# Attention's stores of the mix columns: from GpSimd's DMA queue to SyncE's, in the order of the plan

**Trace summary.** How to read it: one execution, slowest core, us unless ns; L and a number is a source line. 1 busy time by engine, 2 the same in 40 slices (tenths; PEclk the granted TensorE clock), 3 DMA queues, 4 the chain that set the end, 5 groups by cost and what they waited for, 6 DMA issues and landing times. The chain is left out here.

```text
span 3987.7 us, 46527 instructions
## 1 busy us (share of the span) xinstructions
PE 3504.5 (88%) x16732; PEld 2789.2 (70%) x16732; DVE 2282.0 (57%) x4283; ACT 1768.4 (44%) x2980; POOL 176.0 (4%) x310
## 2 busy tenths in 40 slices
PE   8589688899895798877799699599999989999998
PEld 3478466677684676655677488488888868888886
DVE  1431488877882667777666377355445455455445
ACT  0321378778662787878766533221121131121121
POOL 0000011110110100000000000000000000000000
PEclk9699899899895898989899899799999999999999
DMA  8323433222335431111010244411111141111111
GB/s 296 116 90 108 108 102 99 90 91 68 101 107 162 124 89 57 49 42 42 27 33 29 84 143 148 163 43 42 63 42 42 53 156 51 57 42 42 63 42 53
DMA packets 263839, 334.77 MB, mean 84 GB/s; under 512 B 22562, under 2 KB 195778, under 8 KB 263124
## 3 DMA queue, kind: packets, MB, share of 16 engines
q1 hardware_dynamic: 239716, 250.74, 20.0%
q0 software_dynamic: 23952, 81.86, 5.9%
HBM read 242.64 MB, written 89.87 MB: 83 GB/s over the span
## 5 line engine op out<-in xcount | busy, mean ns | idle before, releaser
L1575 PE MATMUL p<-m_h_hi,w_hi 128*128 128x512 f32 x1024 | 401.5, 392 | 47.9 <-DVE m_h_lo L1504 35.5
L1488 DVE TENSOR_TENSOR total<-p,total 128x1024 f32<-128x1024 f32 x256 | 313.0, 1223 | 204.4 <-PE p L1590 202.6
L1590 PE MATMUL p<-w_hi,a_hi 128*128 128x512 f32 x1024 | 401.1, 392 | 17.0 <-DVE w_lo L1462 8.8
L1575 PE MATMUL p<-m_h_lo,w_hi 128*128 128x512 f32 x1024 | 400.7, 391 | 0.0
L1575 PE MATMUL p<-m_h_hi,w_lo 128*128 128x512 f32 x1024 | 400.5, 391 | 0.0
L1590 PE MATMUL p<-w_lo,a_hi 128*128 128x512 f32 x1024 | 400.5, 391 | 0.0
L1590 PE MATMUL p<-w_hi,a_lo 128*128 128x512 f32 x1024 | 400.1, 391 | 0.0
L841 DVE SCALAR_TENSOR_TENSOR rank<-spare,iw,rank 128x1024 f32<-128x1024 f32 (+5 forms) x330 | 332.0, 1021 | 70.0 <-ACT spare L770 64.7
L1472 DVE SCALAR_TENSOR_TENSOR sqr<-p,relu 128x512 f32<-128x512 f32 x128 | 88.5, 691 | 470.2 <-ACT relu L1392 470.2
L770 ACT ACTIVATE spare<-isps 128x1024 f32<-128x1024 f32 (+5 forms) x352 | 280.3, 813 | 116.7 <-PE isps L738 81.9
L738 PE MATMUL isps<-ki,iq_hi 128*128 128x512 f32 (+3 forms) x608 | 238.9, 394 | 91.1 <-ACT spare L770 68.0
(11 more groups left out here) (240 smaller groups left out, 7173.7 us busy)
## 6 DMA issues: line engine op xcount, KB each, us to landing
w_raw<-in_w_ff SPq DMA_DIRECT2D x64, 1024.0 KB, 6.2
ada_w<-in_w_ada SPq DMA_DIRECT2D x12, 2048.0 KB, 9.1
q_hi<-dram_proj_hi SPq DMA_DIRECT2D x128, 128.0 KB, 3.0
q_lo<-dram_proj_lo SPq DMA_DIRECT2D x128, 128.0 KB, 3.1
iq_hi<-dram_proj_hi SPq DMA_DIRECT2D x224, 64.0 KB, 2.5
iq_lo<-dram_proj_lo SPq DMA_DIRECT2D x224, 64.0 KB, 2.5
dram_proj_hi<-r_ev_hi POOLq DMA_DIRECT2D x52, 256.0 KB, 3.1
dram_proj_lo<-r_ev_lo POOLq DMA_DIRECT2D x52, 256.0 KB, 3.6
```

The costliest lines, as they stand in the source:

```text
L1488: nc.vector.tensor_tensor(total[:, t, :], p2[:, t % 2, :], total[:, t, :], ALU.add).then_inc(s_t, 1)
L1575: mm = nc.tensor.matmul(p1[:, u, :], a[:, k, f * P:(f + 1) * P], b[:, k, g * GT:(g + 1) * GT], start=i == 0, stop=i == 3 * KT - 1)
L1590: mm = nc.tensor.matmul(p2[:, t % 2, d * GT:(d + 1) * GT], a[:, slot, f, t * P:(t + 1) * P], b[:, f, d * GT:(d + 1) * GT], start=i == 0, s ...
```

**Old kernel.**

| what | before |
| --- | --- |
| time, median of 3 (lowest to highest) | 3985.34 us (3982.76 to 3987.34) |
| span of the profiled execution | 3987.7 us |
| TensorE / VectorE / ScalarE / GpSimd busy over the span | 88% / 57% / 44% / 4% |
| attention, from SyncE's first load to the last store's issue | 1245.55 to 2251.74 us |
| TensorE / VectorE / ScalarE busy, 1600 to 1800 us | 164.39 / 145.93 / 160.28 us of 200 |
| granted clock of TensorE, 1240 to 1280 and 1600 to 1800 us | 0.50 and 0.94 of full speed |

**Reference program.**

```python
for i in range(S // Q_BLOCK):                      # 16 blocks of 128 queries
    q0, q_end = i * Q_BLOCK, (i + 1) * Q_BLOCK
    oa = diff_attention_block(aq[:, q0:q_end, :, 0], aq[:, q0:q_end, :, 1],
                              ak[:, :q_end, :, 0], ak[:, :q_end, :, 1], av[:, :q_end],
                              lam, lam_init, subln_g[l], q_pos, slopes_a)      # 4 heads
    ob = dsa_block(bq[:, q0:q_end], bk[:, :q_end], bv[:, :q_end],
                   iq[:, q0:q_end], ik[:, :q_end], iw[:, q0:q_end],
                   q_pos, slopes_b, topk)                                      # 8 heads, top 256 keys
    blocks.append(jnp.concatenate([oa, ob], axis=-1))
mix = jnp.concatenate(blocks, axis=1)
x = x + g1 * jnp.einsum('bsm,md->bsd', mix, w_out[l])
```

**Patch.** SyncE's program no longer issues all loads in a row. It loads units 0 to 2 and then walks the plan: behind the last score job of a unit it issues the load three units ahead (with its keys and mask), and at each job that finishes a group it waits for ScalarE's write of `mixst` and stores it. GpSimd keeps ranks and late masks and no longer stores `mixst`; the wait for all stores at the end moves to SyncE. `mixst` stays one buffer.

```diff
--- before.py
+++ after.py
@@ -1968,7 +1968,8 @@
                 load_chosen(2)
 
                 pieces = [(dst, row, g) for g in range(1, NG) for dst, row in places]
-                for n in range(1, len(units)):
+
+                def load_next(n):
                     load_unit(n)
                     if n <= len(pieces):
                         load_keys(*pieces[n - 1])
@@ -1976,6 +1977,25 @@
                     if b >= 2 and b > units[n - 1][1] and b + 1 < SPLIT:
                         load_chosen(b + 1)
 
+                for n in range(1, QU):
+                    load_next(n)
+                outs = 0
+                for job in plan:
+                    g = job.group
+                    if job.kind == "score" and job.n + 1 == units[job.n_unit][2] and job.n_unit + QU < len(units):
+                        load_next(job.n_unit + QU)
+                    elif job.kind == "backed" or job.kind == "out" and not g.sparse:
+                        if g.sparse:
+                            sp.wait_ge(s_te, g.back + 1)
+                            col, width = 512 + (g.g - 2) * 2 * DH, 2 * DH
+                        else:
+                            sp.wait_ge(s_oe, g.n + 1)
+                            col, width = g.g * 2 * P, 2 * P
+                        sp.dma_start(scr.mix[g.block * P:(g.block + 1) * P, col:col + width],
+                                     mixst[:, 0:width]).then_inc(s_mst, 16)
+                        outs += 1
+                sp.wait_ge(s_mst, 16 * outs)
+
             @block.gpsimd
             def _(pool):
                 pool.dma_reset(spent)
@@ -1985,9 +2005,8 @@
 
                 nc.gpsimd.iota(probs[:, 0, 0:P].bitcast(I32), pattern=[[-1, P]], base=-(P - 1),
                                channel_multiplier=2).then_inc(s_io, 1)
-                biased, kept, outs, asked = 1, SPLIT - 1, 0, SPLIT
+                biased, kept, asked = 1, SPLIT - 1, SPLIT
                 for job in plan:
-                    g = job.group
                     if job.kind == "fetch":
                         if job.block > SPLIT:
                             pool.wait_ge(s_mask, job.block - SPLIT)
@@ -2000,16 +2019,6 @@
                         kept = job.block
                     elif job.kind == "bias":
                         biased = job.block
-                    elif job.kind == "backed" or job.kind == "out" and not g.sparse:
-                        if g.sparse:
-                            pool.wait_ge(s_te, g.back + 1)
-                            col, width = 512 + (g.g - 2) * 2 * DH, 2 * DH
-                        else:
-                            pool.wait_ge(s_oe, g.n + 1)
-                            col, width = g.g * 2 * P, 2 * P
-                        pool.dma_start(scr.mix[g.block * P:(g.block + 1) * P, col:col + width],
-                                       mixst[:, 0:width]).then_inc(s_mst, 16)
-                        outs += 1
                     if asked < NB and kept >= asked and biased >= asked - 1:
                         pool.wait_ge(s_bias, asked - 2)
                         pool.wait_ge(s_kept[asked % 2], 16 * ((asked - SPLIT) // 2 + 1))
@@ -2018,7 +2027,6 @@
                                        scr.masks[asked, :, 0:length]).then_inc(s_cl, 16)
                         asked += 1
                 assert asked == NB
-                pool.wait_ge(s_mst, 16 * outs)
 
             @block.tensor
             def _(pe):
```

**Effect.** New time over old: 1.0033, so close to no change.

| | before | changed |
| --- | --- | --- |
| time, median (lowest to highest) | 3986.34 us (3982.76 to 3991.41) | 3997.82 us (3995.71 to 4008.39) |
| span of the profiled execution | 3987.7 us | 3996.7 us |
| attention, first load to the issue of the last store | 1006.2 us | 1021.7 us |
| last store's issue to the output stage's first load | 11.1 us | 2.0 us |
| ScalarE's waits for a store of the mix columns | 7.9 us, 7 times | 28.5 us, 12 times |

The changed kernel is slower: a ratio of 1.0033 (95% interval 1.0022 to 1.0045). Two effects of opposite sign lie in one stage: 15.5 us lost inside attention, 9.1 us gained at its end. In the two profiled executions attention also began at different times (1245.55 and 1249.01 us), though nothing ahead of it was changed.

A forecast was written before the change was run, and what follows sets the result against it. Attention was taken as shared by TensorE, VectorE and ScalarE, each mostly busy, with stores and loads hardly on the path. 3985.3 us, less 8 at the stage's end, plus 2 for collisions, gave 3979.3 us, range 3972 to 3989.

The forecast's parts named there:

- the size of the loss in the early blocks: Attention's first block: stores waiting up to 3.9 us behind a unit's loads were to cost an estimated 2 us.
- The total of the waits before: Inside attention, ScalarE's 7 waits for stores, 7.9 us in all, were the most that moving the stores could give.
- Loads are not on the path: In attention, loads were said not to hold up the work: TensorE's recorded wait for queries is 0.2 us.
- The shorter end of the stage: Boundary from attention's last store to the output stage: about 3 us instead of 11.1 us, 8 us saved.
- The strongest way to the other side: Attention's loads held back 0.2 us for each of 64 units, end gap unchanged: 13 us more, 3998 us; slower given 0.08.

**Why the prediction was wrong.**

**The main cause.** The change made the kernel slower (3997.8 us against 3986.3 us, a ratio of 1.0033) because SyncE, in the first seven query blocks, issues up to 3.9 us of loads ahead of a store that is ready, and ScalarE has one buffer for the mix columns and must wait for that store before it writes the next group. ScalarE's waits for stores rose from 7.9 to 28.5 us, and attention went from 1006.2 to 1021.7 us. With all stores still on SyncE and as late, and only the buffer split into three parts, attention took 997.0 us and the kernel 3973.5 us, against 3984.7 us for the kernel before. With only the stores of blocks 0 to 6 on SyncE the kernel took 4005.8 us against 3984.7 us; with only the later ones, 3980.2 us against 3986.2 us. Attention took 1021.7 to 1023.9 us in the three profiled kernels with the early stores on SyncE and one buffer, and 1005.3 to 1006.6 us in the three with them on GpSimd.

**The step that failed: the size of the loss in the early blocks.** The prediction saw the mechanism, a store behind a unit's loads waits up to 3.9 us and ScalarE feels it in the next group, but put it at a few collisions in the first block and 2 us in all. It measured 18.9 us by the end of block 6, of which 15.8 remained at the end. Two readings were at fault. The collisions are neither few nor in the first block alone: each of the first 27 units, which serve blocks 0 to 6, has six loads (of queries and keys), and 15 of these 42 stores were issued more than 1 us late. And they do not hide: in the kernel before, ten of the groups 3 to 22 already wrote `mixst` (the one buffer of the mix columns) at most 0.3 us after the store before had landed, so there was no slack to take up 2 to 4 us. That could be read from the trace before: inside blocks 0 and 1 its groups were 3.1 to 5.7 us apart, a store took about 2.6 us to land there (the 1.9 us of the prediction is the median over the whole stage), and the six issues that came to stand ahead of a store take 3.9 us. An added delay of 3.9 us does not fit in such a gap. TensorE's granted clock was lower in the changed kernel from 80 to 100 us into the stage (0.63 against 0.94); whether and how much that added to the loss is open.

**The total of the waits before was taken for a bound.** That ScalarE waited 7.9 us for stores bounds what a faster store can give. It says nothing of what a slower one costs.

**Loads are not on the path: right.** With SyncE waiting for every group's result ahead of its loads, but storing nothing, the kernel took 3988.2 us, a ratio of 1.0002 (0.9992 to 1.0011), and TensorE's wait for queries stayed at 0.2 us.

**The shorter end of the stage: right in size and in cause, but it depends on a count.** 8 us were forecast; the time from the last store's issue to the next stage's first load fell from 11.1 to 2.0 us. The prediction put it down to GpSimd closing its software queue after recent stores. The trace of the kernel before has that as one DRAIN of GpSimd, 8.86 us long, between the last landing and the next stage; in the kernel with the stores of blocks 7 to 15 alone on SyncE it ran 272 us before the end, hidden, and the boundary took 2.0 us. What the prediction lacked is that its length goes with the number of software DMAs (those of GpSimd's queue) of the stage: with only the very last store on GpSimd the boundary took 3.4 us (a DRAIN of 1.11 us for 13 DMAs), and with the last 54 stores on it 7.7 us (5.43 us for 66), some 0.08 us each in this stage. In the indexing stage of the kernel before it took only 4.96 us for 151 DMAs, so the count alone does not set it everywhere.

**The strongest way to the other side** was given as 3998 us. That is the time that came, but by luck: it had loads late by 0.2 us at each unit and the boundary unchanged. Loads came in time, and the boundary shrank.

**The sum as it was.** In the profiled executions: 15.5 us lost in attention, 9.1 us gained at its end, 3.5 us from a stage ahead of it that the change does not touch, 0.9 us less behind it, 9.0 us in all (3987.7 to 3996.7 us). The medians lie 11.5 us apart. The two effects of the change make 6.4 us of that, less than the 8.8 us at the low end of the ratio's interval, so 2 us or more are in neither. In each of the five other runs, too, the median lies 3 to 9 us higher against the kernel before than its attention and its boundary say. Each kernel has one profiled execution, and where the rest arises stays open.

The Trainium skill's "DMA: Bandwidth & Descriptors", in the section "Issuing engines are not separate DMA queues", says that issuing on several engines saves only the sequencer's time to start a DMA, usually small beside the DMA itself. Here that time was not small: six issues in a row, some 0.6 us each, took SyncE 3.9 us and stood ahead of a store that lands 1.6 us after its own issue (median of the 64 KB stores). The same page's "Latency and other measured facts" gives a shorter time to the first byte for hardware-described DMAs (about 0.6 us) than for software-described ones (about 1 us). The trace shows landings and not first bytes, and these point the same way: 1.6 us to landing from SyncE and 1.9 us from GpSimd.

**What to carry to other kernels.**

Before a store moves to a queue that also loads, compare three times per group where groups are closest together: the gap between two writes of its buffer, the store's time to landing, and the longest run of issues that can stand ahead of it. If they do not fit, give the buffer a second part or keep the store on a queue that is idle. GpSimd's DRAIN after software DMAs has a cost at the end of a stage (8.86 us here); let its last DMA lie well before the end, and look for that DRAIN among the sequencer's instructions, as a timeline of the engines' work shows only a gap.

**What the runs showed of the hardware.**

- GpSimd ends a stage in which it issued DMAs with a DRAIN. In attention it took 8.86, 5.43 and 1.11 us after 108, 66 and 13 DMAs whose last came at the end, and in the last stage 2.82 us after 34: about 0.08 us for each. It took only 4.96 us after the 151 DMAs of the indexing stage, so the count is not the whole rule, and what else enters is open.
- With its last DMA 272 us before the end, GpSimd's DRAIN (5.00 us for 54 DMAs, 3.56 us for 12, both begun before the last of these had landed) ran beside the other engines' work, and the next stage started 0.40 us after the last landing.
- A 128-row store's issue on SyncE takes 0.33 us when nothing stands ahead of it and 0.58 us right behind other issues, by the timelines above (medians of 67 and 29 stores of the changed kernel: 0.34 and 0.58 us). A load of queries takes 0.63 us each when two follow one another (1.26 us).
- In a chain of dependent groups the delays added up almost in full: 20.6 us more of ScalarE's waits stand beside 18.9 us lost by block 6. Some 3 us of it came back in blocks 7 and 8.
